# Window and selected scores from keys split into high and low halves on 128 rows

## The diff under test

Each float32 key tile (both groups on 128 rows) becomes one tile per group with the group's 64 rows twice: the upper rows hold the keys rounded to FP32R, the lower rows the remainder after rounding. The queries are split into two tiles, `q_hi` and `q_lo`, each with the same 64 rows twice. A score is then two FP32R passes over 128 rows in place of one float32 matmul over 64 rows. ScalarE rounds, VectorE subtracts: window keys in turn 1, queries in turn 2, selected keys of the two groups in turns 8 and 10. The selected keys are loaded later, after the last value transposes. `q_lo` and `q_hi` lie where the second late weight buffer was, so its load is issued after the last scores. Some semaphores are merged.

```diff
+        kwin_in = [at(f"kwin_in{g}", 80.25 + 2.5 * g, [WK]) for g in range(NG)]
+        kwin = [at(f"kwin{g}", 80.25 + 2.5 * g, [WK], F32R) for g in range(NG)]
+        kslc_in = [at(f"kslc_in{g}", 116.25 + 4 * g, [T]) for g in range(NG)]
+        kslc = [at(f"kslc{g}", 116.25 + 4 * g, [T], F32R) for g in range(NG)]
+        khigh = at("khigh", 85.25, [WK], F32R)
+        q_hi, q_lo = at("q_hi", 24, [NH, P], F32R), at("q_lo", 28, [NH, P], F32R)
...
-            for dst, s in ((kwin, S_KW), (kslc, S_KS)):
-                ts = slice(first_token(s), T)
-                sp.dma_start(dst[:, ts], staged[s][:, ts]).then_inc(k_in, 16)
+            for g in range(NG):
+                for half in (TOP, BOT):
+                    sp.dma_start(kwin_in[g][half], staged[S_KW][HB[g], WIN0:T]).then_inc(win_in, 16)
...
-            for i in range(2):
-                load_late(sp, i)
+            load_late(sp, 0)
+            sp.wait_ge(v_tr, N_VALUES)
+            for g in range(NG):
+                for half in (TOP, BOT):
+                    sp.dma_start(kslc_in[g][half], staged[S_KS][HB[g]]).then_inc(slc_in, 16)
...
+            UN.wait(sp, UALL - 1, "scores")
+            load_late(sp, 1)
...
+        def act_keys(act, h):
+            if h == 1:
+                act.wait_ge(win_in, 64)
+                for g in range(NG):
+                    nc.scalar.activation(kwin[g][TOP], kwin_in[g][TOP], ACT.Copy)
+                    if g:
+                        act.wait_ge(keys_low, WIN_KEYS + g)
+                    nc.scalar.activation(khigh[BOT], kwin_in[g][BOT], ACT.Copy).then_inc(keys_high, 1)
+            if h == 2:
+                for g in range(NG):
+                    heads = slice(NM * g, NM * g + NM)
+                    for half in HB:
+                        ins = nc.scalar.activation(q_hi[half, heads], QT[HB[g]], ACT.Copy)
+                    ins.then_inc(keys_high, 1)
+            if h in (8, 10):
+                g = (h - 8) // 2
+                act.wait_ge(slc_in, 32 * (g + 1))
+                nc.scalar.activation(kslc[g][TOP], kslc_in[g][TOP], ACT.Copy)
+                for half in range(2):
+                    act.wait_ge(keys_low, SLC_KEYS + 2 * g + half)
+                    nc.scalar.activation(khigh[BOT, 0:512], kslc_in[g][BOT, 512 * half:512 * half + 512],
+                                         ACT.Copy).then_inc(keys_high, 1)
+        def dve_keys(dve, h):
...
+                    tt(kwin[g][BOT], kwin_in[g][BOT], khigh[BOT].bitcast(F32), ALU.subtract).then_inc(keys_low, 1)
...
+                        ins = tt(q_lo[half, heads], QT[HB[g]], q_hi[HB[g], heads].bitcast(F32), ALU.subtract)
...
+                    tt(kslc[g][BOT, cols], kslc_in[g][BOT, cols], khigh[BOT, 0:512].bitcast(F32),
+                       ALU.subtract).then_inc(keys_low, 1)
...
         def pe_scores(pe, u):
             if u == 0:
-                pe.wait_ge(k_in, 32)
+                pe.wait_ge(keys_low, QUERIES + NG)
...
+            if u == NH:
+                pe.wait_ge(keys_low, SLC_KEYS + 2 * NG)
             for a in range(0, n * P, 512):
                 w = min(512, n * P - a)
-                last = nc.tensor.matmul(pair(0)[:, a:a + w], QT[r, m], keys[r, first * P + a:first * P + a + w],
-                                        start=True, stop=True)
+                for q, z in ((q_hi, False), (q_lo, True)):
+                    last = nc.tensor.matmul(pair(0)[:, a:a + w], q[:, head], keys[:, a:a + w], start=not z, stop=z)
...
# act_attn, turn h
                 act_cmp(act, h)
+                act_keys(act, h)
                 if odd and during(s, SU):
                     SB.wait(act, s, "exp")
                     SB.done("log", ...)
# dve_attn, turn h
                 dve_cmp(dve, h)
+                dve_keys(dve, h)
```

More of the change, by code:

```diff
@@ L272, in build @@
         x_in = [sem(f"x_in{i}") for i in range(NX)]
-        x_ss, x_norm, x_tr, x_hi, x_lo, eps_set = (sem(n) for n in (
-            "x_ss", "x_norm", "x_tr", "x_hi", "x_lo", "eps_set"))
+        x_ss, x_norm, x_tr, x_hi, x_lo, start_set = (sem(n) for n in (
+            "x_ss", "x_norm", "x_tr", "x_hi", "x_lo", "start_set"))
+        ZEROS, EPSILON, PADS = 1, 2, 4
         def load_x(sp, i):
@@ L332, in build @@
         cw_in = at("cw_in", 192.5, [P])
-        zeros, zeros_set = at("zeros", 193.5, [P]), sem("zeros_set")
+        zeros = at("zeros", 193.5, [P])
         normg = at("normg", 193, [GD])
@@ L349, in build @@
         gc = lambda n: consts[:, GI[n]]
-        (g_small_in, cw_ok, pads_ok, conv_sum, conv_act, ab_tr, ab_tok) = (sem(n) for n in (
-            "g_small_in", "cw_ok", "pads_ok", "conv_sum", "conv_act", "ab_tr", "ab_tok"))
+        (g_small_in, cw_ok, conv_sum, conv_act, ab_tr, ab_tok) = (sem(n) for n in (
+            "g_small_in", "cw_ok", "conv_sum", "conv_act", "ab_tr", "ab_tok"))
         gs_a, gs_d, gs_p, sq_ok, ss_ok = (sem(n) for n in ("gs_a", "gs_d", "gs_p", "sq_ok", "ss_ok"))
@@ L412, in pe_proj @@
             spare = PS[:, 0, 0:P]
-            pe.wait_ge(zeros_set, 1)
+            pe.wait_ge(start_set, ZEROS)
             keep_busy(spare, 18, zeros[:])
@@ L500, in act_proj @@
             nc.scalar.preload_act_table_set("sqrt_and_others")
-            act.wait_ge(eps_set, 1)
+            act.wait_ge(start_set, EPSILON)
             for i in range(TB + 1):
@@ L514, in act_proj @@
                     if c == 0:
-                        act.wait_ge(pads_ok, 2)
+                        act.wait_ge(start_set, PADS)
                     if c >= 2:
@@ L580, in dve_proj @@
         def dve_proj(dve):
-            nc.vector.memset(zeros[:], 0.0).then_inc(zeros_set, 1)
-            nc.vector.memset(eps_t, EPS).then_inc(eps_set, 1)
+            nc.vector.memset(zeros[:], 0.0).then_inc(start_set, 1)
+            nc.vector.memset(eps_t, EPS).then_inc(start_set, 1)
             dve_norm(dve)
-            nc.vector.memset(xpad[0][:, 0:CONV - 1], 0.0).then_inc(pads_ok, 1)
-            nc.vector.memset(xpad[1][:, 0:CONV - 1], 0.0).then_inc(pads_ok, 1)
+            nc.vector.memset(xpad[0][:, 0:CONV - 1], 0.0).then_inc(start_set, 1)
+            nc.vector.memset(xpad[1][:, 0:CONV - 1], 0.0).then_inc(start_set, 1)
             dve.wait_ge(own_evac, 1)
@@ L1092, in build @@
         sv_tok = at("sv_tok", 32, [4, TB, P])
-        kslc, kwin = at("kslc", 80.25, [T]), at("kwin", 84.25, [T])
+        WK = WT * P
+        kwin_in = [at(f"kwin_in{g}", 80.25 + 2.5 * g, [WK]) for g in range(NG)]
[4 more added lines that the diff above has]
+        q_hi, q_lo = at("q_hi", 24, [NH, P], F32R), at("q_lo", 28, [NH, P], F32R)
         vslc, vwin = at("vslc", 88.25, [TB, P]), at("vwin", 128.5, [TB, P])
@@ L1120, in build @@
         ncst = lambda n: consts[:, NI[n][0]:NI[n][1]]
-        (n_in, cmp_in, win_ok, k_in, vraw_in, v_tr, v_tok, kc_done, kc_evac, vc_tr, vc_ok, zeros_ok, o_sq, o_sum,
+        (n_in, cmp_in, win_ok, vraw_in, v_tr, v_tok, kc_done, kc_evac, vc_tr, vc_ok, zeros_ok, o_sq, o_sum,
          mask_ok, mask_all) = (sem(n) for n in (
-             "n_in", "cmp_in", "win_ok", "k_in", "vraw_in", "v_tr", "v_tok", "kc_done", "kc_evac", "vc_tr",
+             "n_in", "cmp_in", "win_ok", "vraw_in", "v_tr", "v_tok", "kc_done", "kc_evac", "vc_tr",
              "vc_ok", "zeros_ok", "o_sq", "o_sum", "mask_ok", "mask_all"))
-        cmp_v_in = sem("cmp_v_in")
+        win_in, slc_in, keys_high, keys_low = (sem(n) for n in ("win_in", "slc_in", "keys_high", "keys_low"))
+        WIN_KEYS, QUERIES, SLC_KEYS = 0, NG, 2 * NG
         wc_in = [sem("wc_in0"), sem("wc_in1")]
@@ L1209, in unit @@
             if selected:
-                return g, m, head, 1, 0, TB, kslc, vslc, maskg[:, g]
-            return g, m, head, 2, TB - WT, WT, kwin, vwin, ncst("window")
+                return g, m, head, 1, 0, TB, kslc[g], vslc, maskg[:, g]
+            return g, m, head, 2, TB - WT, WT, kwin[g], vwin, ncst("window")
         def during(u, count):
@@ L1224, in sp_attn @@
                 load_gate(sp, i)
-            sp.dma_start(cmpT[1][:], staged[S_VC]).then_inc(cmp_v_in, 16)
+            sp.dma_start(cmpT[1][:], staged[S_VC]).then_inc(n_in, 16)
             sp.dma_start(consts[:, 0:o], A["c_nsa"]).then_inc(n_in, 16)
             sp.dma_start(wcmp[1][:], A["cmp_wv"]).then_inc(wc_in[1], 16)
-            for dst, s in ((kwin, S_KW), (kslc, S_KS)):
-                ts = slice(first_token(s), T)
-                sp.dma_start(dst[:, ts], staged[s][:, ts]).then_inc(k_in, 16)
+            for g in range(NG):
+                for half in (TOP, BOT):
+                    sp.dma_start(kwin_in[g][half], staged[S_KW][HB[g], WIN0:T]).then_inc(win_in, 16)
             for i in range(GRAW, len(EARLY)):
@@ L1274, in pool_attn @@
             low.then_inc(late_low, 1)
+        tt, red = nc.vector.tensor_tensor, nc.vector.tensor_reduce
         def pe_values(pe, i):
@@ L1351, in pe_cmp @@
                 pe_cmp_out(pe)
+        def act_keys(act, h):
[21 more added lines that the diff above has]
```

(35 more changed lines are left out.)

## The computation

```python
def native_sparse_attention(q, kv, gate_logits, ...):
    qh = (q * (dh ** -0.5)).reshape(b, s, g_, hg, dh)      # 2 key groups, 4 heads each, dh = 64
    ...
    ss = jnp.einsum('bqghd,bgqkld->bghqkl', qt, kg)         # selected blocks
    ps = jax.nn.softmax(jnp.where(smask, ss, MASK_NEG))
    o_s = jnp.einsum('bghqkl,bgqkld->bqghd', ps, vg)
    sw = jnp.einsum('bqghd,bsgd->bghqs', qt, kwt)           # window of 512 keys
    pw = jax.nn.softmax(jnp.where(wmask, sw, MASK_NEG))
    o_w = jnp.einsum('bghqs,bsgd->bqghd', pw, vwt)
    o = gates[..., 0:1] * o_cmp + gates[..., 1:2] * o_slc + gates[..., 2:3] * o_win
```

## The kernel as it stood

| what | value |
|---|---|
| time, median of 3 runs | 755.29 us (754.08 to 759.12) |
| time of the profiled execution | 753.75 us |
| its span, slowest core (4) | 752.0 us |
| spans of all cores | 739.7 to 752.0 us |
| TensorE busy | 711.2 us (95%) |
| VectorE busy | 423.1 us (56%) |
| ScalarE busy | 282.7 us (38%) |
| GpSimd busy | 126.5 us (17%) |
| chain that ended last | PE 79%, DVE 12%, DMA 4%, ACT 2% |

### Its profile

How to read it: one execution, slowest core, us unless ns; L and a number is a source line. 1 busy time by engine, 2 the same in 40 slices (tenths; PEclk the granted TensorE clock), 3 DMA queues, 4 the chain that set the end, 5 groups by cost and what they waited for, 6 DMA issues and landing times.

```text
span 752.0 us, 10415 instructions; the slowest of 8 cores (739.7 to 752.0 us)
## 1 busy us (share of the span) xinstructions
PE 711.2 (95%) x4315; PEld 554.9 (74%) x4315; DVE 423.1 (56%) x596; ACT 282.7 (38%) x365; POOL 126.5 (17%) x168
## 2 busy tenths in 40 slices
PE   7989999999899999999999799899999889999996
PEld 7776678887687787887878555465676778888885
DVE  4615306366995533242323466968755497877783
ACT  5422133234211112112122324564542846666661
POOL 1411212354241242222220000010400000000000
PEclk9989999999999999999999999899999998888887
DMA  8915401001223222122031994222160698799930
GB/s 248 278 60 187 149 29 32 28 29 57 66 68 78 69 60 71 52 85 76 28 141 37 312 314 151 103 85 85 41 212 0 201 351 316 209 341 352 334 134 28
DMA packets 31071, 103.32 MB, mean 137 GB/s; under 512 B 12416, under 2 KB 13104, under 8 KB 24880
## 3 DMA queue, kind: packets, MB, share of 16 engines
q1 hardware_dynamic: 30816, 102.56, 41.7%
q10 hardware_dynamic: 208, 0.09, 0.1%
HBM read 94.65 MB, written 8.00 MB: 136 GB/s over the span
## 4 chain that ended last, share of the span: by engine, by line
PE 79%; DVE 12%; DMA 4%; ACT 2%; issue 2%; SPq 0%; PEldq 0%; DVEq 0%; PEld 0%
PE PS L716 16%; PE PS L1750 15%; PE PS L255 14%; PE PS L1187 6%; PE PS L819 4%; PE PS L1470 3%; PE PS L1492 3%; PE PS L476 3%; DMA gate_raw<-in_w_own 2%; PE PS L824 1%; PE PS L1478 1%; DVE late_lo L1736 1%; PE PS L850 1%; DMA xin<-in_x 1%; DMA g_pre<-in_g_mix_pre 1%
## 5 line engine op out<-in xcount | busy, mean ns | idle before, releaser
L1736 DVE TENSOR_TENSOR late_lo<-ring,late_hi 128x2048 fp32r<-128x2048 f32 x41 | 93.6, 2291 | 20.6 <-ACT late_hi L1732 20.5
L716 PE MATMUL PS<-hT_lo,w_hi 128*128 128x512 f32 (+1 forms) x224 | 88.7, 396 | 0.0
L716 PE MATMUL PS<-hT_hi,w_hi 128*128 128x512 f32 (+1 forms) x224 | 88.5, 395 | 0.0
L716 PE MATMUL PS<-hT_hi,w_lo 128*128 128x512 f32 (+1 forms) x224 | 88.5, 395 | 0.0
L1732 ACT ACTIVATE late_hi<-ring 128x2048 fp32r<-128x2048 f32 x41 | 78.0, 1912 | 25.0 <-PE PS L1750 22.2
L236 POOL CAST w_hi<-w_raw 128x256 fp32r<-128x256 f32 (+1 forms) x74 | 35.6, 521 | 268.4 <-PE PS L716 146.4
L241 POOL TENSOR_TENSOR w_lo<-w_raw,w_hi 128x256 fp32r<-128x256 f32 (+1 forms) x74 | 78.0, 1083 | 1.9
L255 PE MATMUL PS<-hT_hi,w_hi 128*128 128x512 f32 x144 | 59.2, 411 | 4.7 <-DVE hT_lo L310 4.7
L255 PE MATMUL PS<-hT_hi,w_lo 128*128 128x512 f32 x144 | 57.8, 401 | 0.0
L255 PE MATMUL PS<-hT_lo,w_hi 128*128 128x512 f32 x144 | 57.6, 400 | 0.0
L1187 PE MATMUL PS<-gate_raw,h_own 128*128 128x512 f32 x96 | 49.8, 647 | 2.8 <-DMA gate_raw<-in_w_own 2.0
(11 more groups left out here) (321 smaller groups left out, 1375.9 us busy)
## 6 DMA issues: line engine op xcount, KB each, us to landing
ring<-in_w_own SPq DMA_DIRECT2D x42, 1024.0 KB, 8.8
gate_raw<-in_w_own SPq DMA_DIRECT2D x24, 512.0 KB, 8.6
w_raw<-in_w_ctx SPq DMA_DIRECT2D x23, 512.0 KB, 4.2
own_raw<-in_w_own SPq DMA_DIRECT2D x4, 2048.0 KB, 11.2
staged<-staging SPq DMA_DIRECT2D x12, 512.0 KB, 4.9
xin<-in_x SPq DMA_DIRECT2D x8, 512.0 KB, 8.2
svraw<-staged SPq DMA_DIRECT2D x1, 2048.0 KB, 9.8
skT<-staged SPq DMA_DIRECT2D x2, 1024.0 KB, 8.3
```

The costliest lines, as they stand in the source:

```text
L716: last = nc.tensor.matmul(PS[:, 6 + half, s.start - 512 * half:512], w[b][:, k, :], r[:, k, s], start=(n == 0), stop=(n == PER_JOB - 1))
L1736: nc.vector.tensor_tensor(late_lo[i % NSPLIT][:], ring[i % NRAW][:], late_hi[i % NSPLIT][:].bitcast(F32), ALU.subtract).then_inc(late_low, 1)
```

## Expected

The prediction took TensorE's queue to set the attention stage's pace after the first window heads. 12 us saved less 7 and 2 us for splits gave 3 us gained: 752.5 us, range 745 to 759 us.

## Timing with the edit

Run time went up by 1.4%.

The kernel before took 755.29 us (median of 5 runs, 754.08 to 759.12), the changed one 769.53 us (median of 5, 760.76 to 775.5). The ratio is 1.0136 with a 95% interval of 1.0091 to 1.0181: about 10 us more by the ratio, 14 us by the medians. The changed kernel's median counts two runs in which the cores of one die had a lower clock than the others, which the ratio leaves out.

A forecast was written before the change was run, and what follows sets the result against it.

The forecast's parts named there:

- 12 us saved on TensorE: Window and selected scores in the attention stage: two rounded passes save 8.0 us on eight selected and 4.2 on six window heads.
- 7 us for the splits at the head of the attention stage: Turn 1 onward: ScalarE's key wait and splits, and VectorE's late stick-breaking plus 4 us of subtractions, cost 7 us on the path.
- 2 us for those in its middle: Turns 8 and 10: the selected keys' splits, where ScalarE's copies are already on the chain, cost some 2 us more.
- the wait until 441 us and the eviction at about 451 us: Turn 1: ScalarE idles until window keys land about 441 us; the gate eviction moves from 445 to about 451 us.
- its way to the slower side: The late start chains through both engines up to the masks, costing 14 us with TensorE's clock lowered; about 758 us.
- VectorE is nearly full up to 475 us: Head of the attention stage: VectorE, nearly full, gets its first 6 us of stick-breaking work 13 us late.
- 8.0 us for eight selected heads: Selected heads: scores cost about 0.92 us in place of 1.91, 1.0 us less each, 8.0 us for eight.
- 4.2 us for six window heads: Window heads: scores cost about 0.6 us in place of 1.27, 0.7 less each; the first two give nothing.
- TensorE's queue would stay the limit: Attention stage after the first window heads: TensorE's queue sets the pace, the chain staying on it from 490 to 586 us.

## Review

### Why the prediction was wrong, point by point

The forecast was 752.5 us, 3 us faster, as 12 us saved on TensorE less 7 us for the splits at the head of the attention stage and 2 us for those in its middle. The kernel became 1.36% slower (interval 0.91 to 1.81%), 755.29 to 769.53 us by the medians. All three terms were off: the first cost was 14.0 us, the second 7 to 9 us, and the saving was some 4.5 us.

**The main cause.** The new splits stand in turns of ScalarE's program where TensorE comes to wait for them. The larger of two such places is turn 1: ScalarE meets its wait for the window keys there, while these keys are queued behind the stage's other loads. It stood idle 20.4 us, until 441.3 us, and all that followed on it in program order moved back, the gate eviction (ScalarE's copy of the gates' product out of PSUM) of turn 2 among it, for which TensorE then waited 10.8 us. With only the order of the loads changed, the keys issued first, the wait was 1.4 us, the first window score came 56.4 us after the stage began in place of 67.2 (53.2 in the kernel before), and the time was 1.0040 of the kernel before in place of 1.0136: some 7 of the 10 us that the ratio shows. The other place is turns 8 and 10, below.

**The place of this loss was foreseen, its size was not.** The forecast had the wait until 441 us and the eviction at about 451 us, and the trace has 441.3 and 451.24. That both agree is in part luck, as this core began the attention stage 3.9 us earlier than the one from which the forecast was read. Counted from that beginning, the keys landed after 32.5 us and not 27.9, mostly because one load had become four, issued one after another from 416.1 to 419.1 us, and the eviction came 10.1 us later than before, not 6. The forecast priced this delay and VectorE's work behind it at 7 us; 14.0 us were measured. The step that failed is this term: its delay was too short, and it did not count that TensorE runs at a lower granted clock after an idle stretch. On the profiled core of the changed kernel, TensorE was nearly idle from 441 to 452 us, and then the same instructions were slower: 4 gate records took 3.75 us, 16 score matmuls of the compressed branch 2.81 us and 8 gate records 6.45 us. The chain of waits of the kernel before has them so:

```profile
445.79 1.95 PE PS L1187 x4
447.74 1.53 PE PS L1313 x16
449.27 3.63 PE PS L1187 x8
...
461.06 0.61 ACT gates L1203
```

These three groups alone are 5.9 us. The next gate eviction (461.06 us here, 473.15 us in the changed kernel) closes the same stretch of work. Over all cores the median of the first of the two evictions moved from 32.3 to 41.9 us after the stage began, and the median time from it to the next from 16.2 to 21.2 us.

The granted clock by stretch says the same (windows of core 6 of the changed kernel, then of core 4 of the kernel before; the clock is the third number from the end):

```profile
408.00:441.00 33.00, 27.07 (x240) 18.97 (x240) 12.21 (x17) 6.64 (x7) 0.00 (x0) 0.95 0.96 291
441.00:467.00 26.00, 15.23 (x34) 7.22 (x34) 19.36 (x19) 11.71 (x16) 0.00 (x0) 0.61 0.25 87
467.00:487.00 20.00, 14.20 (x190) 10.63 (x190) 13.86 (x20) 12.71 (x16) 0.00 (x0) 1.00 0.52 151
487.00:527.00 40.00, 30.55 (x143) 20.91 (x143) 27.73 (x37) 21.66 (x31) 3.58 (x4) 0.79 0.25 83
```

```profile
445.00:465.00 20.00, 17.49 (x183) 11.13 (x183) 12.66 (x14) 8.89 (x12) 0.00 (x0) 0.98 0.43 133
476.00:519.00 43.00, 42.33 (x203) 25.80 (x204) 33.85 (x49) 23.66 (x34) 2.93 (x4) 0.94 0.24 71
```

A mean of 0.61 is a mixture of the two levels, 1.2 and 2.4 GHz. The Trainium skill, TensorE: Matmul & The Clock Gate, "What's actually happening", says that the clock gate falls to the lower level when the array has been idle and rises again with activity; these rows agree, with 0.95 up to the idle stretch (408 to 441 us), 0.61 through it and after it, and 1.0 from 467 to 487 us. The forecast named this only as its way to the slower side, at 758 us (its own terms, 14 and 2 us paid and 12 us saved, add up to 759), and that too was short. Its premise that VectorE is nearly full up to 475 us was a misreading: from 445 to 465 us it was busy 12.66 of 20 us (the third busy time of the row of the kernel before).

**A cost the wait does not have alone.** In the kernel before with only the wait added, the time grew by 0.63% (about 4.7 us) and the first window score came 3.5 us later. With the splits and hardly a wait (keys issued first) it was 3.2 us. Together they were 14.0 us, twice their sum, 7.3 us more than it. The evictions divide this excess. The first came 2.4 us later with the wait alone and 4.3 us later with the keys first, but 9.6 us later with both; 1.5 us of the difference is that the wait itself ended later. In the kernel before, core 4, ScalarE stood idle 13.8 us for TensorE ahead of this eviction: a wait alone lies mostly in that gap, and splits behind the wait do not. From the first eviction to the next it was 17.7 us with the wait alone, 16.0 us with the keys first and 21.2 us with both. So some 3 us of the excess are delay and some 4 us slower matmuls. Together the two keep TensorE idle until the clock falls on most cores; with the wait alone six of eight cores kept or soon regained it. Of the cores of the changed kernel, two (3 and 5) reached the first window score in 62.2 and 62.4 us and six took 66.2 to 68.1 us; core 5 had a mean clock of 0.95 from 452 to 466 us, core 6 had 0.56. The kernel before has one such core as well: core 3, with 0.72 there, took 61.3 us. That the clock makes the slower part of the excess is argued from these rows; no run held the clock fixed.

**The splits of the selected keys cost 7 to 9 us, not 2.** The forecast saw that ScalarE's copies in turns 8 and 10 are on the chain, and put the splits there at some 2 us. The step that failed is this term. ScalarE's own work was already 2.3 us in each turn (1.04 us and twice 0.63 us), 4.6 us for both, and it stands behind 3.2 us of stick-breaking work (a copy, an Abs and an Exp) and ahead of the copy that TensorE reads next. To this came 1.49 and 0.76 us in which ScalarE waited between its halves for VectorE's subtraction. TensorE waited 5.2 and 4.2 us for ScalarE's copy there, against 0.6 us in all before, and was slow after it: 8 transposes took 1.96 us against 1.06, 10 value matmuls 2.37 us against 1.06 and 32 of the stick-breaking branch 3.22 us against 1.90, with a granted clock of 0.79 from 487 to 527 us against 0.94 from 476 to 519 us before (rows above). With these splits moved to turns 9 and 11, the window heads took 52.7 us in place of 61.5 (53.4 in the kernel before), or 54.5 us in place of 61.8 where the window split stood in turn 3, and the ratio there fell from 1.0086 to 1.0015.

**The saving was read nearly right per instruction and was less than half of that on the path.** A selected head's scores fell from 1.91 to 0.92 us, as forecast, and a window head's from 1.27 to 0.69 us, where about 0.6 was forecast. The forecast summed 8.0 us for eight selected heads and 4.2 us for six window heads. The selected heads took 67.5 us against 73.2, so 5.7 us; with both splits at better places and float32 matmuls put back, the stage grew by 4.5 us, 4.1 of it in the selected heads and 0.4 in the window heads. The step that failed is that TensorE's queue would stay the limit once it was shorter. In the selected heads of the changed kernel a wait for ScalarE's copy, 1.03 us, followed by 1.44 us of issue (time for which the profile shows no wait), appears in the chain at 561.5 us where the kernel before has none. Over the window and selected heads with both splits moved, TensorE waited 1.5 us for ScalarE's copies `pT`, 1.4 us for VectorE's copy `spT` and 2.9 us at issue (core 4); with the float32 matmuls it was 0.5 us, 0.6 us and none (core 7). That these waits are what the shorter scores ran into in the window heads is argued from them; no run took the added work of ScalarE and VectorE away.

**With both placements mended the change is worth nothing measurable.** With the window split in turn 3 and the selected splits in turns 9 and 11 the ratio was 1.0015 (0.9982 to 1.0049). The stage keeps about 5.8 us of cost for the splits and the later loads (185.3 us with float32 matmuls, against 179.5 before) and gets 4.5 us back.

**Open.** A longer attention stage does not come back in full as time: moving the window split out of turn 1 shortened the stage by 11 us and the ratio fell by 0.5%. Issuing the keys first shortened it by the same 11 us, on another chip, and the ratio fell by 1.0%; with the selected splits in turns 9 and 11 moving the window split to turn 3 took the ratio down by 1.1%. So the times put the cost of this one placement at 4 to 8 us, by the kernels compared. The last stage, which the change does not touch, took 146 to 163 us from core to core. In the kernel before from 610 to 700 us (windows of cores 2 and 6):

```profile
610.00:700.00 90.00, 85.44 (x418) 71.05 (x417) 78.51 (x58) 59.78 (x51) 0.00 (x0) 0.96 0.90 309
...
610.00:700.00 90.00, 87.70 (x388) 74.18 (x388) 71.41 (x54) 56.12 (x49) 0.00 (x0) 0.81 0.88 301
```

Core 2 needed 147.5 us for that stage, core 6 161.1 us. The changed kernel has the same two kinds, 147.7 us on core 2 and 161.7 us on core 6. Why some cores have the lower clock there, and whether the length of the attention stage bears on it, was not settled.

### What to carry to other kernels

A wait put into an in-order engine costs what that engine has behind it, up to the next point at which the limiting engine reads from it; look up when the awaited load lands and where it stands in its queue before choosing the turn. New work on such an engine, even if it is short, belongs in a turn in which it has little else ahead of what the limiting engine reads next; look at which of two engines really waits for the other before moving it. Halving an instruction on the limiting engine is worth its saving only up to the next engine's time in the same turn, so add the new work to that engine's turn first, and price an idle stretch of TensorE with the slower instructions after it.

### What the runs showed of the hardware that was not expected

- An idle TensorE is paid twice. After about 10 us of near idleness the same 16 matmuls took 2.81 us and not 1.53 us, these and 12 records of the gates around them 13.0 us and not 7.1 us, and the mean granted clock was 0.56 from 452 to 466 us.
- VectorE's subtraction of 64x512 took 1.42 us while GpSimd worked on the mask (a copy from 499.45 to 500.49 us and an addition behind it) and 0.69 us in turn 10 with GpSimd idle. The Trainium skill, GPSIMD Engine Reference, "Key points", says that the two engines share their SBUF interfaces and contend when VectorE has two SBUF inputs; this pair of rows agrees, at twice the time.
- The four loads of window keys, 160 KB each, took 20.8 to 22.2 us to land when issued last of the stage's first loads, and 7.3 to 10.4 us when issued first. The DMA share was 0.96 from 408 to 441 us in the changed kernel, and with only the order of issue changed the loads landed some 13 us sooner. The Trainium skill, DMA: Bandwidth & Descriptors, "Issuing engines are not separate DMA queues", says that DMAs run on the same 16 DMA engines and interleave, whichever engine starts them; SyncE issued all of these loads, so no run here shows it for several engines.
